# Router and token gather from the raw residual, and a spread by token, in a two-block network with a mixture of experts

## The diff under test

The r2 norm is no longer applied before the router. The raw residual is turned to token-major per output tile, and the router multiplies it by weights that hold the norm's gain and the scale; each token's norm factor multiplies the logits, and the shift enters as a constant row. The token-major residual is kept in fp32 (x_rows) and gathered by one fp32 matmul where there were three in bf16; the token's factor is in the selection, and gain and shift are applied when ScalarE copies the gathered tokens. The down projection's result is scaled by the gate row g2 when it is read, now on VectorE alone. The spread has tokens on the output partitions and adds to the token-major residual. The router takes its second choice over all 32 experts with a penalty instead of over 8 of the group, and its rank products are in bf16. The count is read ahead of the first gather, the checks for further passes are nested, and ScalarE's square-root table is loaded ahead of the end. Channels of the residual are laid out in another order (stream_rows, and in_order on the host).

```diff
+        x_rows = v3(carve(region, TT * D), D)
         oute = v3(carve(region, 2 * D), D)
         selT = v3(carve(region, 2 * T), T)
-        hrest = v3(sc2_t[:], D)
         xe = v3(sc2_t[:], KD * 2 * CAP)
-        yacc = scr1
+
+        r_tok = v3(sc1_t[:], D)
+        g2_diag = sc1_t[:, 0:D]
+        g2_row = resid_t[:, 0:D]
         wsel = v3(stat[:], 2 * TT * CAP)
 
         at[0] = 0
         sgate, hid, hidT = (carve(hT_t, DE) for _ in range(3))
-        sel = v3(carve(hT_t, 2 * TT * CAP).bitcast(BF16), 2 * TT * CAP)
+        sel = v3(carve(hT_t, 2 * 2 * TT * CAP), 2 * TT * CAP)
...
+        def stream_rows(w):
+
+            return w.rearrange("(p k) n -> p k n", p=P)
+
+        wi, wco, wso, wo_, wdn = stream_rows(w_in), rows(w_conv_out), rows(w_ssm_out), rows(w_o), rows(w_down)
+        wi2, wpm, wpd, wo2 = stream_rows(w_in2), rows(w_pm), rows(w_pd), rows(w_out2)
...
+        def further_passes(eng, n_max, do_pass, b=1):
+
+            with eng.If(n_max > b * CAP):
+                do_pass(b)
+                if b + 1 < NPASS:
+                    further_passes(eng, n_max, do_pass, b + 1)
+                    eng.sem_inc(sem_("passes_done"), 1)
...
-                pool.wait_ge(sem_("part_ready"), c + 1)
-                nc.gpsimd.tensor_tensor(hrest[:, c, :], hrest[:, c, :], hpart[0][:, c, :],
-                                        ALU.subtract).then_inc(sem_("rest_ready"), 1)
-            for c in range(TT):
-                pool.wait_ge(sem_("part_ready"), TT + c + 1)
-                nc.gpsimd.tensor_tensor(hpart[2][:, c, :], hrest[:, c, :], hpart[1][:, c, :],
-                                        ALU.subtract).then_inc(sem_("rest_ready"), 1)
-
 
...
+            pe.wait_ge(sem_("route_ready"), 1)
+            mm(bank[7][:, 0:EG + E_], ones, route_sum, start=True, stop=True).then_inc(sem_("route_const"), 1)
             R = EG + E_
-            for k in range(KD):
-                pe.wait_ge(sem_("r2_out"), k + 1)
-                last = mm(bank[5][0:R, 0:T], wr[:, k, :], hT[:, k, :], start=k == 0, stop=k == KD - 1)
-            last.then_inc(sem_("rows_done"), 1)
+            wr = v3(wroute[:], R)
+            out2_bank = [bank[TILE["out2", t] % NB] for t in range(4)]
+
+            def out2_tile(t, ready=None):
+                w = v3(have("out2", t // 2)[:], 512)
+                tile("out2", t, 0, KD, lambda k, m: w[:, k, (2 * (t % 2) + m) * P:(2 * (t % 2) + m + 1) * P], gates2, ready)
+
+            def route_pair(t):
+
+                wait_read(pe, TILE["out2", t])
+                if t == 2:
+                    pe.wait_ge(sem_("lg_bias"), 1)
+                for c in range(TT):
+                    for m in range(2):
+                        o = (t % 2 * 2 + m) * P
+                        last = tr(bank[4 + 2 * c + t // 2][:, o:o + P], resid[:, 2 * t + m, c * P:(c + 1) * P], ident)
+                last.then_inc(sem_("turned"), 1)
+                for k in (2 * t, 2 * t + 1):
+                    last = mm(out2_bank[0][0:R, 0:T], wr[:, k, :], resid[:, k, :], start=k == 0, stop=k == KD - 1)
+                if t == 3:
+                    last.then_inc(sem_("rows_done"), 1)
+
+            out2_tile(0, lambda k: pe.wait_ge(sem_("merged2"), k // 2 + 1))
+            out2_tile(1)
+            route_pair(0)
+            out2_tile(2)
+            route_pair(1)
+            out2_tile(3)
+            route_pair(2)
+            route_pair(3)
+
+            pe.wait_ge(sem_("rows_copied"), 2)
+            for c in range(TT):
+                last = tr(out2_bank[1][:, c * R:(c + 1) * R], logit_rows[0:R, c * P:(c + 1) * P], ident[0:R, 0:R])
+            last.then_inc(sem_("logit_done"), 1)
...
+                mm(out2_bank[2 + half][:, 0:512], ones, g2_diag[:, half * 512:(half + 1) * 512], start=True,
+                   stop=True).then_inc(sem_("g2_done"), 1)
+
+            pe.wait_ge(sem_("mask_ready"), 1)
+            pe.wait_ge(sem_("rows_read"), 4)
+            mm(bank[4][:, 0:E_], before_b[:], mask_b[:, 0, :], start=True, stop=True)
+            mm(bank[4][:, E_:2 * E_], before_b[:], mask_b[:, 1, :], start=True, stop=False)
+            mm(bank[4][:, E_:2 * E_], ones_b[:], mask_b[:, 0, :], start=False, stop=True)
+            mm(bank[4][:, 2 * E_:3 * E_], ones_b[:], mask_b[:, 0, :], start=True, stop=False)
+            mm(bank[4][:, 2 * E_:3 * E_], ones_b[:], mask_b[:, 1, :], start=False, stop=True).then_inc(sem_("rank_done"), 1)
+            pe.wait_ge(sem_("g2_read"), 2)
...
-                        for n in range(3):
-                            last = mm(bank[m // 4][:, (m % 4) * 2 * CAP:(m % 4 + 1) * 2 * CAP],
-                                      hpart[n][:, c, m * P:(m + 1) * P], sel[:, r, c * 2 * CAP:(c + 1) * 2 * CAP],
-                                      start=(c, n) == (0, 0), stop=(c, n) == (TT - 1, 2))
+                        last = mm(bank[m // 4][:, (m % 4) * 2 * CAP:(m % 4 + 1) * 2 * CAP],
+                                  x_rows[:, c, m * P:(m + 1) * P], sel[:, r, c * 2 * CAP:(c + 1) * 2 * CAP],
+                                  start=c == 0, stop=c == TT - 1)
...
-                    b = v3(bank[6 + q % 2][:], T)
-                    for m in range(2):
-                        j = 2 * q + m
-                        last = mm(b[:, m, :], oute[:, r, j * P:(j + 1) * P], selT[:, r, :],
-                                  start=True, stop=True)
-                    last.then_inc(sem_("spread_done"), 1)
+                    mm(bank[6 + q % 2][:], selT[:, r, c * P:(c + 1) * P], oute[:, r, half * 512:(half + 1) * 512],
+                       start=True, stop=True).then_inc(sem_("spread_done"), 1)
...
 
-            moe_pass(0)
             pe.wait_ge(sem_("counted"), 1)
             n_max = pe.value_load(cnt_i[0:1, 0:1], min_val=0, max_val=T)
-            for b in range(1, NPASS):
-                with pe.If(n_max > b * CAP):
-                    moe_pass(b)
-
-            for half in range(2):
-                pe.wait_ge(sem_("x_final"), 4 * half + 4)
-                for c in range(TT):
-                    for k in range(4):
-                        last = tr(bank[2 * c + half][:, k * P:(k + 1) * P], resid[:, half * 4 + k, c * P:(c + 1) * P], ident)
-                    last.then_inc(sem_("xT_done"), 1)
+            moe_pass(0)
+            further_passes(pe, n_max, moe_pass)
 
 
...
-            norm("r2", resid, lambda q: wait_read(act, TILE["out2", q]), b=lambda k: mod[:, 24 + k:25 + k], dst=hT)
...
+            def square(c, half):
+                f(hT_t[:, 0:512], bank[4 + 2 * c + half][:], ACT.Square,
+                  accum_out=ssum[:, 2 * c + half:2 * c + half + 1]).then_inc(sem_("squared"), 1)
+                act.wait_ge(sem_("squared"), (1, 3, 2)[2 * c + half])
+
+            def copy_rows(c, half):
+                f(x_rows[:, c, half * 512:(half + 1) * 512], bank[4 + 2 * c + half][:], ACT.Copy
+                  ).then_inc(sem_("rows_read"), 1)
+
+            act.wait_ge(sem_("turned"), 2)
+            for c in range(TT):
+                square(c, 0)
+                copy_rows(c, 0)
+            act.wait_ge(sem_("turned"), 4)
+            square(0, 1)
             act.wait_ge(sem_("rows_done"), 2)
-            f(logit_rows[0:EG + E_, :], bank[5][0:EG + E_, 0:T], ACT.Copy).then_inc(sem_("rows_copied"), 1)
-            act.wait_ge(sem_("norm_ssq"), norm_count("r2"))
-
-            def read_h(c):
-
-                dst = hrest[:, c, :].rearrange("p (m i) -> p m i", m=KD)
-                for half in range(2):
-                    act.wait_ge(sem_("htok_done"), 2 * half + c + 1)
-                    own.do(f(dst[:, :, half * 64:(half + 1) * 64],
-                             bank[2 * c + half][:].rearrange("p (i m) -> p m i", m=KD), ACT.Copy))
-                f(hpart[0][:, c, :], hrest[:, c, :], ACT.Copy).then_inc(sem_("part_ready"), 1)
-
-            read_h(0)
+            f(logit_rows[0:EG + E_, :], bank[TILE["out2", 0] % NB][0:EG + E_, 0:T], ACT.Copy
+              ).then_inc(sem_("rows_copied"), 1)
+            act.wait_ge(sem_("rows_var"), 1)
+            f(rsum[:, 0:2], rsum[:, 0:2], ACT.Sqrt).then_inc(sem_("rows_std"), 1)
+            copy_rows(0, 1)
             act.wait_ge(sem_("route_exp"), 1)
             f(r_exp, r_exp, ACT.Exp).then_inc(sem_("route_exped"), 1)
-            read_h(1)
             act.wait_ge(sem_("route_exp"), 2)
             f(r_e2, r_e2, ACT.Exp).then_inc(sem_("route_exped"), 1)
-            for c in range(TT):
-                act.wait_ge(sem_("rest_ready"), c + 1)
-                f(hpart[1][:, c, :], hrest[:, c, :], ACT.Copy).then_inc(sem_("part_ready"), 1)
-
+            act.wait_ge(sem_("turned"), 4)
+            for half in range(2):
+                act.wait_ge(sem_("g2_done"), half + 1)
+                f(g2_row[:, half * 512:(half + 1) * 512], bank[TILE["out2", 2 + half] % NB][:], ACT.Copy
+                  ).then_inc(sem_("g2_read"), 1)
...
-                for q in range(2):
```

(189 more changed lines are left out.)

125 lines of the change are left out of this document (46 added, 79 removed).

## What the kernel has to compute

```python
def rmsnorm(x, g):
    xf = x.astype(jnp.float32)
    y = xf * lax.rsqrt(jnp.mean(xf * xf, axis=-1, keepdims=True) + NORM_EPS)
    return (y * g.astype(jnp.float32)).astype(x.dtype)
...
def hierarchical_moe(h, w_group, b_group, w_expert, b_expert, w_gate, w_up, w_down):

    B, S, D = h.shape
    t = h.reshape(B * S, D)
    T = t.shape[0]
    g_prob = jax.nn.softmax((t @ w_group).astype(jnp.float32) + b_group, axis=-1)
    g_w, g_idx = lax.top_k(g_prob, 1)
    e_logits = ((t @ w_expert).astype(jnp.float32) + b_expert).reshape(T, N_GROUPS, EXPERTS_PER_GROUP)
    e_in_group = jnp.take_along_axis(e_logits, g_idx[:, :, None], axis=1)[:, 0]
    e_prob = jax.nn.softmax(e_in_group, axis=-1)
    e_w, e_idx = lax.top_k(e_prob, EXPERT_TOPK)
    e_w = e_w / jnp.sum(e_w, axis=-1, keepdims=True)
    weights = (g_w * e_w).reshape(-1)
    expert = (g_idx * EXPERTS_PER_GROUP + e_idx).reshape(-1)
    order = jnp.argsort(expert)
    tok = order // EXPERT_TOPK
    xs = t[tok]
    sizes = jnp.bincount(expert, length=N_EXPERTS).astype(jnp.int32)
    hid = jax.nn.silu(lax.ragged_dot(xs, w_gate, sizes)) * lax.ragged_dot(xs, w_up, sizes)
    out = lax.ragged_dot(hid.astype(xs.dtype), w_down, sizes)
    out = out * weights[order][:, None].astype(out.dtype)
    y = jnp.zeros_like(t).at[tok].add(out.astype(t.dtype))
    return y.reshape(B, S, D)
...
        x = x + g1[:, None, :] * (merged @ w_out[l])

        h2 = rmsnorm(x, norm2_g[l]) * (1.0 + sc2[:, None, :]) + sh2[:, None, :]
        y_ffn = hierarchical_moe(h2, w_group[l], b_group[l], w_expert[l], b_expert[l],
                                 w_gate[l], w_up[l], w_down[l])
        x = x + g2[:, None, :] * y_ffn
    return rmsnorm(x, final_g)
```

## Baseline

| | us |
| --- | --- |
| median of 3 runs (lowest to highest) | 1449.48 (1446.59 to 1449.53) |
| the profiled execution, its own time | 1453.21 |
| its span in the trace | 1451.3 |
| PE (matmul) busy | 1360.8, 94% |
| DVE (VectorE) busy | 610.1, 42% |
| ACT (ScalarE) busy | 237.4, 16% |
| POOL (GpSimd) busy | 56.7, 4% |

### One profiled run, no edit

The page is one execution under the profiler, slowest core; times in us unless marked ns, Lnnn a source line. Parts: engine busy times, 40 slices in busy tenths (PEclk is TensorE's granted clock), DMA queues, the critical chain, the costliest instruction groups (busy, mean ns, idle before and its releaser), DMA issues.

```text
span 1451.3 us, 18299 instructions
## 1 busy us (share of the span) xinstructions
PE 1360.8 (94%) x6948; PEld 974.3 (67%) x6948; DVE 610.1 (42%) x1271; ACT 237.4 (16%) x437; POOL 56.7 (4%) x59
## 2 busy tenths in 40 slices
PE   6999999999989999996998999769999999999994
PEld 4888888888878888885865778644444443444442
DVE  2662388998335777504024444342122121321212
ACT  1321133211112000002102340221111111101111
POOL 0001001200001111000000000010000000000000
PEclk9999999999999999999999999979999999999997
DMA  5445333335366887858333333449999999999960
GB/s 194 174 132 158 116 116 117 117 116 174 125 207 243 298 300 257 250 159 348 112 121 116 113 120 117 182 171 429 427 429 428 429 428 429 428 428 429 428 270 33
DMA packets 118109, 350.76 MB, mean 242 GB/s; under 512 B 5152, under 2 KB 66592, under 8 KB 105760
## 3 DMA queue, kind: packets, MB, share of 16 engines
q1 hardware_dynamic: 115824, 348.69, 62.7%
q10 hardware_dynamic: 2224, 1.23, 0.3%
HBM read 348.86 MB, written 1.05 MB: 241 GB/s over the span
## 4 chain that ended last, share of the span: by engine, by line
PE 86%; DMA 7%; DVE 5%; issue 1%; ACT 1%; SPq 0%; DVEq 0%; ACTq 0%
PE bank L591 43%; PE bank L935 18%; DMA arena<-in_w_up 6%; PE bank L780 5%; PE bank L980 4%; PE bank L860 4%; PE bank L917 2%; PE bank L802 2%; PE bank L630 1%; PE bank L689 1%; PE bank L726 1%; PE bank L818 1%; DVE stat L1325 0%; DVE scratch L1813 0%; DMA arena<-in_x 0%
## 5 line engine op out<-in xcount | busy, mean ns | idle before, releaser
L591 PE MATMUL bank<-hT,dense 128*128 128x256 f32 x2112 | 463.5, 382 | 7.9 <-ACT hT L1041 7.9
L591 PEld LDWEIGHTS bank<-hT,dense 128*128 128x128 f32 x2112 | 403.4, 192 | 64.4 <-issue 9.2
L935 PE MATMUL bank<-arena,scratch 128*64 128x512 f32 x768 | 168.2, 594 | 5.5 <-DMA arena<-in_w_up 4.1
L591 PE MATMUL bank<-arena,dense 128*128 128x256 f32 x768 | 167.8, 381 | 0.0
L591 PEld LDWEIGHTS bank<-arena,dense 128*128 128x128 f32 x768 | 146.9, 191 | 20.6 <-issue 0.3
L935 PEld LDWEIGHTS bank<-arena,scratch 128*64 128x64 f32 x768 | 57.1, 137 | 111.5 <-issue 111.5
L935 PE MATMUL bank<-arena,hT 128*64 128x512 f32 x512 | 113.4, 595 | 0.0
L1820 DVE TENSOR_TENSOR hT<-hT,bank 128x512 f32<-128x512 f32 x16 | 16.6, 1039 | 219.6 <-PE bank L935 219.6
L1417 DVE SCALAR_TENSOR_TENSOR arena<-arena,par 128x256 f32<-128x256 f32 x240 | 98.8, 490 | 0.0
L935 PEld LDWEIGHTS bank<-arena,hT 128*64 128x64 f32 x512 | 35.4, 137 | 66.1 <-issue 63.9
L780 PE MATMUL bank<-region,dense 128*128 128x256 f32 x352 | 76.1, 379 | 0.0
(11 more groups left out here) (271 smaller groups left out, 1003.5 us busy)
## 6 DMA issues: line engine op xcount, KB each, us to landing
arena<-in_w_up SPq DMA_DIRECT2D x32, 2048.0 KB, 17.2
arena<-in_w_down SPq DMA_DIRECT2D x32, 2048.0 KB, 14.9
dense<-in_w_in SPq DMA_DIRECT2D x24, 2048.0 KB, 7.8
arena<-in_w_gate SPq DMA_DIRECT2D x16, 2048.0 KB, 12.5
dense<-in_w_gate SPq DMA_DIRECT2D x16, 2048.0 KB, 18.0
arena<-in_w_ada SPq DMA_DIRECT2D x12, 2048.0 KB, 8.2
dense<-in_w_ffn_up SPq DMA_DIRECT2D x22, 1024.0 KB, 7.5
dense<-in_w_ffn_down SPq DMA_DIRECT2D x8, 1408.0 KB, 7.1
```

Of the source, the lines that this page charges most:

```text
L591: last = mm(dst, chunk(k, m), src[:, k, :], start=k == 0, stop=k == k_n - 1)
L935: last = mm(dst[e * CAP:(e + 1) * CAP, :], tokens(k, e), w[e][:, k, :], start=k == 0, stop=k == k_n - 1)
```

## A guess before measuring

PE and the DMA weight stream at 429 GB/s were taken as close limits in the loop, chains of small steps outside it. Terms -13 + 3 - 12.5 = -22.5 us gave 1427 us, range 1418 to 1437.

## Timing with the edit

The edit saved 1.2% of the run time.

| | before | after |
| --- | --- | --- |
| median of 4 runs, us | 1449.51 | 1432.84 |
| lowest to highest, us | 1446.59 to 1451.13 | 1429.7 to 1434.0 |
| profiled execution, its own time, us | 1453.21 | 1429.7 |

The ratio of after to before is 0.9878, with a 95% interval of 0.9862 to 0.9895: 16.7 us less by the medians, a gain of 1.2% that is clear of the noise. So the difference is taken apart by stretch, each from a landmark that both kernels have.

The account below looks back on a forecast made before the run.

Parts of the forecast that it names:

- Ahead of the loop: From the last output tile to the first gather: without r2 norm and GpSimd subtractions, the loop starts some 13 us earlier.
- four steps: Before the first gather: last residual tile and logits 4.7 us, routing 4.2, rank and selection 1.9, token count wait about 3.5.
- In the loop: Expert loop: PE gains about half a microsecond of work per pair, most under the weight stream; 3 us added in all.
- The gather: In the expert loop: a gather of 16 in fp32 takes 4.0 us, against 3.0 us for 48 matmuls in bf16.
- the spread: In the expert loop: PE time for the spread falls from 3.9 us to about 3.4.
- the product: In the expert loop: the contiguous product saves some tenths of a microsecond.
- The other side: In the loop: PE passes the weight stream, slot waits add 2.5 us a pair, 1467 us in all; slower 0.02.
- Behind the loop: From the loop's end to the kernel's end: one branch, complete residual and early table leave 11 us of 23.6, 12.5 less.

## Afterwards

### Why the prediction held in its range and was wrong in the loop

The kernel was forecast at 1427 us in a range of 1418 to 1437; it took 1432.84 us, against 1449.51 before. A gain of 22.5 us was forecast from three terms, 13 us ahead of the loop, 12.5 us behind it and 3 us given back within it, and 16.7 came.

**The main cause of the gain.** It is the two chains outside the loop: from the output projection to the first gather 74.88 us for 86.87, and from the last addition to the end 10.4 us for 23.6. Together that is 25.2 us, of which the loop gives back 6.8 us (479.01 for 472.22).

**Ahead of the loop: right in mechanism, near in size.** About 13 us were forecast and 12.0 came. One part is GpSimd. Four VectorE operations on 16 columns took 2.1 us each while GpSimd subtracted, because they ended with its operations. With GpSimd's subtractions cut to 8 columns in the kernel before, they took 0.2 us, the first gather came 6.4 us earlier, and the kernel took 1443.71 us for 1451.68. The Trainium skill, "GPSIMD Engine Reference", Key points, says that GpSimd shares its interfaces to SBUF with VectorE and that contention arises with operations that have two SBUF inputs. The traces agree, as the four were all such (2.08 us beside a GpSimd operation of 2.12 us, 0.18 us beside one of 0.20 us). The rest of the gain is that the norm and the turning no longer stand between the last output tile and the router; this is read from the two traces, and no run takes it apart. Of what was gained, the changed kernel spends 4.0 us again: its first gather waits for the token count. The selection is ready at 934.27 us and the gather starts at 938.41; between them VectorE works out weights, weighted selection and count, 3.1 us, and 1.01 us pass from the count to the gather. With TensorE and ScalarE reading the count behind the loop the stretch took 70.88 us for 74.88. The prediction had 3.5 us for this. From the last output tile to the first gather it had 14.3 us in all, and 16.2 came (922.24 to 938.41), each of four steps being 0.3 to 0.6 us longer than estimated.

**In the loop: the step that failed.** The prediction said that a pair of experts would cost PE half a microsecond more, most of it hidden under the weight stream, and 3 us in all. It was 6.8 us. The gather cost nearly what was forecast, 0.94 us more for a pair where 1.0 was said (7.34 us for 5.47 on the chain of one turn of four experts). The term that failed is the spread. It was forecast to fall by half a microsecond a pair, and it fell by 0.04 (61.5 us for 62.2 over 16 pairs). No reason had been given for that fall. Eight matmuls of 256 columns became four of 512, with the same columns in total: an estimate from the groups is 0.24 us a record before (62.2 us in 256) and 0.48 us after (61.5 us in 128), and the weight loads, 0.19 us each, had run beside the matmuls already.

What it did to the loop follows from one turn. Where PE sets the time, a turn went from 57.74 us to 59.34: +1.87 gather, -0.34 product, -0.09 spread, +0.16 of smaller changes. The weight stream sets 58.77 us a turn, so PE passed it. Six turns took 356.0 us for 351.6, and the first turn is 2.3 us longer as well, since PE set its time in both kernels. With the 1.0 us a turn that the spread was to give back, a turn of PE would be about 58.4 us by these numbers, an estimate; that is below the stream, and most of PE's extra work would have been hidden as forecast. By the prediction's own terms PE would even have lost less than half a microsecond a pair, as 1.0 us for the gather less 0.5 for the spread less some tenths for the product is 0.2 to 0.3.

**The limits were shown from both sides.** With three bf16 matmuls put back in the gather alone, a turn took 58.75 us where the weight stream set it and 57.75 us where PE did, the loop 471.0 us and the kernel 1426.85 us. With only one, the loop took 468.5 us and the kernel 1422.82 us, the DMA engines full at 428 GB/s. So the fp32 gather costs this kernel 6 to 8 us (1432.84 against 1426.85, and 479.0 against 471.0 in the loop), and ScalarE's eight scaled copies of 0.47 us and VectorE's second read cost nothing that shows.

**The other side.** The warning was that PE, with 1 us more of gather a pair and no relief, would pass the stream, that each of its waits would then add 2.5 us a pair, and that the kernel would take 1467 us. The condition came near to true: PE's work grew by 0.80 us a pair and it passed the stream. The price did not come. The weight load is no longer on the chain, and a turn is longer than the stream by 0.57 us, as the old chain had had 1.0 us of room and only what went beyond it showed.

**Behind the loop: right, with one piece not named.** 12.5 us were forecast, and 13.2 came. Nothing is left there of the residual (3.27 us), the transposes (3.69) and the table load (1.28). Skipping the passes takes 3.04 us for some 6.1. With the checks one after the other in the changed kernel it took 6.1 us again, and the kernel 1438.8 us. Gone too are 2.80 us ahead of the transposes, in which the engine waits for nothing that the profile shows; the prediction gave no price for them. The Trainium skill, "Runtime: NRT & Kernel Launch", Instruction fetch mechanics, says that a taken branch out of the window already fetched has to fetch its target by DMA before execution goes on. The trace fits this for two of three branches and does not show the fetch: with three checks in a row the first shows 0.51 us and the other two 2.46 and 3.05 us in which the engine waits for nothing that the profile shows.

### What to carry to other kernels

When two limits lie within a few per cent of each other, work out the whole chain of one turn for each of them, and count a saving only if it is on that chain: fewer matmuls with the same columns in total are no saving where the weight loads were hidden. Time outside the loop, where no engine is busy, is the cheaper place to look: a helper engine's large operation can hold up a chain of tiny ones, and a branch over a large block can have a price though it is skipped (here 2.4 to 3.1 us for the second and the third check of a row, and 3.04 us for one alone). Before a value is read ahead of a loop for use behind it, see which engine's first work then has to wait for it.

### What the runs showed of the hardware that was not expected

- A two-input VectorE operation of only 128x16 that starts beside a GpSimd operation of 2.12 us ends with it, after 2.08 us. So it was for all four. The price is that of the GpSimd operation, not of its own size.
- With one bf16 matmul in the gather PE is busy for only 90.93 us from 1200 to 1300 us, and the mean granted clock there is 0.97. The first group of 32 gate and up records behind a wait for weights then takes 8.4 to 9.4 us in five of seven turns, for 7.09 with three. One of 9.15 us (from 1037.00 us) had a granted clock of 0.77, between the two levels of 1.2 and 2.4 GHz, and one of 7.09 us (from 1213.26 us) had 1.00. Six turns took 354.3 us, for 351.5 us with three.
- The stretch ahead of the output projection is worked alike in all kernels, but takes 868.6 and 868.5 us in the two profiled executions with the old channel order, and 863.4 to 867.0 us in the five with the new one. From 400 to 600 us the granted clock was 0.98 in both of the former and 1.00, 0.98, 0.98, 1.00 and 0.99 in the latter; the two at 1.00 are the two that took 863.5 and 863.4 us. At 0.98 some 2 us remain that may come from the channel order; this was not tried.
